# One stage in place of three: normalising, input projection and decays of a hybrid encoder block

## The chip, the cores and the metric

One NeuronCore of a Trainium2 chip runs the whole program. The metric is the device time of one execution in microseconds (us).

## The reference

One layer over 2304 tokens (2048 of a prompt and 256 of a sample, each its own sequence), width 1024, all in float32:

```python
h = rmsnorm(x, norm1_g)
proj = h @ w_in                        # 3600 columns: b, c, h (512 each), q, k, v (512 each), z (512), ab (16)
y_a = conv_mixer(bch, ...)             # b * conv3(c * h), RMS norm over groups of 64
y_b = deltanet_mixer(qkv, z, ab, ...)  # conv3 + silu on q, k, v; q and k l2-normalised;
                                       # gated delta rule in both directions, summed, gated norm
x = x + concat(y_a, y_b) @ w_o
x = x + hier_moe(rmsnorm(x, norm2_g), ...)
return rmsnorm(x, final_norm_g)
```

Of the 16 columns `ab`, eight give the log decays `g = -exp(a_log) * softplus(ab + dt_bias)` of 4 heads in 2 directions, and eight give `beta = sigmoid(ab)`. The delta rule needs the running sum of `g` within each chunk and factors made of it.

## The kernel before, in words

The program is a row of stages, each a `Block` in which every engine has its own instruction list; a stage begins when all engines have ended the one before. The stages are constants, `normalise`, `project`, `decays`, `delta`, `output`, routing, experts and `finish`. Tokens are cut into 18 tiles of 128.

**`normalise` (L196).** SP loads a tile of x (L223) into a ring of three. ScalarE squares and sums it (L239), then takes the root (L241). VectorE inverts the root (L265) and scales the tile into a second ring, `xn` (L267). TensorE transposes it in 8 pieces (L297) into one of three pairs of PSUM banks. ScalarE copies the transposed tile, rounded to float32r, into `hT_high` (L246), and VectorE writes the rest into `hT_low` (L274). Root and scaling of tile t + 1 stand ahead of the copies of tile t. GpSimd builds masks meanwhile. SP loads five small inputs at the end (L130) and waits for them.

**`project` (L309).** Weights come as 28 tiles of 1024 x 128 (7 jobs, c h b q z k v, for each of 4 groups g) into four slots (L392; c, h, b, q of the first group take slots 0 to 3). GpSimd splits each into a rounded high and a low part (L463, L465). The tokens are cut into six column chunks of 256 to 412; the product of one job with one chunk is 24 matmuls into one of six banks (L511): 8 pieces of the width, and for each high x high, high x low, low x high. ScalarE takes c and z to `side` (L591, L596) and q, k, v to `raw` (L579), VectorE gates and convolves (L670 to L692), ScalarE squares (L610, L611), GpSimd takes the low part of the squares (L470), TensorE sums them over partitions (`sums`, L529 and L530), ScalarE takes the root (L619), VectorE inverts and multiplies (L699 to L704), and SP stores to `feat` in DRAM (L409). TensorE's order is written out by hand: `opening(g)` is c and h of chunk 0; `rest(g)` is b of chunk 0, then for each later chunk c, h, `sums("b", c - 1)`, b; then z, q, k, v with the sums of q and k between. Ahead of its work SP sends six small priming DMAs, one after the other (L441), which set the semaphores of the output buffers. At the end TensorE makes the gate product `ab`: 6 chunks of 384 columns with 16 weight columns (L565), with `sums("k")` of the last chunk between the second and the third; ScalarE copies each chunk (L648) and SP stores it to `ab_rows` (L448).

**`decays` (L726).** SP loads `ab_rows` (L749). TensorE turns it in 18 small transposes (L763). VectorE and ScalarE make softplus and `g` (L785 to L792, L805 to L809), TensorE sums `g` within chunks by four f32 matmuls (L767, L768) and turns the sums (L771), ScalarE copies these rows (L812), SP stores them to `gc_rows` (L752), and ScalarE's exponentials fill `gates` (L815, L816). GpSimd clears O (L757).

**`delta` (L819).** SP loads rows of `gc_rows` (L896) and q, k, v (L903) for both directions. VectorE's `emit` adds each step's result to O (L1151), 36 times.

Of the kernel before, what the change touches and what calls it, by code (L numbers as in the profile page):

```python
# [29 lines left out]
P = 128  # L30
# [10 lines left out]
NCH = 6  # L41
CH = T // NCH
# [153 lines left out]
def normalise(nc, k, dram, hT):  # L196

    with ExitStack() as ctx:  # L200
        b = Bufs(nc, ctx, "normalise_")
        U = 3
        ring = lambda name, shape: [b.sb(f"{name}{p}", shape) for p in range(U)]
        x, xn = ring("x", [P, D]), ring("xn", [P, D])
        sq = b.sb("sq_junk", [P, D])
        ss, rt, ri = ring("ss", [P, 1]), ring("rt", [P, 1]), ring("ri", [P, 1])
        tp = [[b.ps(f"tp{p}{h}", [P, 4, P]) for h in range(2)] for p in range(U)]
        loaded = [b.sem(f"x_loaded{p}") for p in range(U)]
        summed, rooted, inverted, scaled = b.sem("x_summed"), b.sem("x_rooted"), b.sem("x_inverted"), b.sem("x_scaled")
        turned, copied = b.sem("x_turned"), [b.sem("x_copied0"), b.sem("x_copied1")]  # L210
        small, filled, selected = b.sem("small_loaded"), b.sem("masks_filled"), b.sem("masks_selected")
        block = ctx.enter_context(nc.Block())

        def through_tiles(eng, first, last, step):

            with eng.Fori(first, last) as j:
                for p in range(U):
                    step(p, j, j * U + p)

        @block.sync  # L220
        def _(sp):
            def load(p, t):
                sp.dma_start(x[p][:, :], dram["x"][bass.ds(t * P, P), :]).then_inc(loaded[p], 16)  # L223

            def reload(p, j, t):

                sp.wait_ge(scaled, t - (U - 1))
                load(p, t)

            for p in range(U):  # L230
                load(p, p)
            through_tiles(sp, 1, NT // U, reload)
            small_inputs(sp, k, dram, small)

        @block.scalar
        def _(act):
            def root(p, j, t):
                act.wait_ge(loaded[p], j * 16 + 16)
# [9 lines left out]
            def both(p, j, t):  # L248
                root((p + 1) % U, j + (p + 1) // U, t + 1)
                copy(p, t)  # L250
# [58 lines left out]
def project(nc, k, dram, hT, feat, ab_rows, lg):  # L309
# [9 lines left out]
    with ExitStack() as ctx:  # L319
# [66 lines left out]
        def _(sp):  # L386
# [49 lines left out]
            for j in "chbq":  # L436
                load(j, 0)
# [1730 lines left out]
```

## Time and profile before

| | |
|---|---|
| median of 3 runs | 2839.96 us (2837.41 to 2841.09) |
| the profiled execution | 2843.91 us, span 2842.2 us |
| TensorE, VectorE, ScalarE, GpSimd busy | 91%, 65%, 36%, 45% of the span |
| mean granted clock of TensorE | 0.952 of 2.4 GHz |
| normalising and masks | from 5.0 us to 64.2 us |
| projection, with the gate product at its end | from 65.0 to 843 us |
| decays | from 843.85 to 858.3 us |
| delta stage's first DMA | 858.67 us |

Times in rows count from the start of the span. PE is TensorE (PEld its weight loads), DVE VectorE, ACT ScalarE, POOL GpSimd, SP SyncE; a q behind a name is that engine's sequencer. In a row of the timeline stand the start, the duration, the engine, the line and the operation with out <- in, how many instructions were merged (x), and in brackets how long the engine had been idle and what released it. The granted clock is a share of 2.4 GHz: 1.00 or 0.50.

### The profile page before, as it was taken

What the parts mean: (1) busy time and instruction counts of PE and PEld (TensorE: products, weight loads), DVE (VectorE), ACT (ScalarE), POOL (GpSimd) and SP (SyncE); (2) the same over time, 40 slices, a digit from 0 to 9 for tenths busy, and PEclk for the clock granted to TensorE, in tenths of its full rate; (3) what the DMA queues carried; (4) which work ended last, traced back from release to release, by engine and by line L of the source; (5) the groups of instructions that cost most, each with busy time, mean ns of one, the idle gap of its engine ahead of it and who ended that gap; (6) DMA issues with size and microseconds to landing.
All of it is one profiled execution on the core that took longest, in us unless ns stands there. A gap on an engine that the chain in (4) does not pass through costs nothing. (4 is left out here: it accounts for less than half of the span.)

```text
span 2842.2 us, 44846 instructions
## 1 busy us (share of the span) xinstructions
PE 2593.8 (91%) x14945; PEld 2303.2 (81%) x14946; DVE 1844.0 (65%) x2201; ACT 1016.9 (36%) x2174; POOL 1274.2 (45%) x949
## 2 busy tenths in 40 slices
PE   4999999999987999999979993898999999999991
PEld 3999999999966999999868883776787878878770
DVE  6366566565645777777743326789767666687773
ACT  6155163461643433443332222322233233333323
POOL 3223212221216567667512220566656666666660
PEclk6999999999998999999989996999999999999995
DMA  4012111111114222222044444496777777887777
GB/s 164 18 61 65 43 44 58 53 60 42 48 38 120 68 60 82 63 66 78 6 158 147 147 135 185 148 375 238 236 229 235 235 231 236 271 290 230 236 265 280
DMA packets 223038, 408.14 MB, mean 144 GB/s; under 512 B 14408, under 2 KB 103736, under 8 KB 222904
## 3 DMA queue, kind: packets, MB, share of 16 engines
q1 hardware_dynamic: 207624, 350.91, 35.4%
q0 software_dynamic: 15296, 55.59, 8.1%
q8 instruction: 83, 1.36, 0.2%
q14 instruction: 35, 0.29, 0.0%
HBM read 326.01 MB, written 80.44 MB: 143 GB/s over the span
## 5 line engine op out<-in xcount | busy, mean ns | idle before, releaser
L511 PE MATMUL project_proj<-hT_high,project_w_high 128*128 128x412 f32 (+3 forms) x1392 | 472.3, 339 | 9.5 <-POOL project_w_low L465 9.0
L511 PE MATMUL project_proj<-hT_low,project_w_high 128*128 128x412 f32 (+3 forms) x1392 | 471.8, 339 | 0.0
L511 PE MATMUL project_proj<-hT_high,project_w_low 128*128 128x412 f32 (+3 forms) x1392 | 471.8, 339 | 0.0
L1913 PE MATMUL experts_h<-experts_w_high,experts_xT_high 128*128 x832 | 338.8, 407 | 20.6 <-DVE experts_w_low L1813 12.5
L1813 DVE TENSOR_TENSOR experts_w_low<-experts_w_whole,experts_w_high 128x2048 fp32r<-128x2048 f32 x128 | 335.0, 2617 | 4.4
L1913 PE MATMUL experts_h<-experts_w_low,experts_xT_high 128*128 x832 | 333.7, 401 | 0.0
L1913 PE MATMUL experts_h<-experts_w_high,experts_xT_low 128*128 x832 | 328.7, 395 | 0.0
L470 POOL TENSOR_TENSOR project_squares_low<-project_squares_whole,project_squares_high 128x410 fp32r<-128x410 f32 (+1 forms) x72 | 75.6, 1050 | 507.1 <-ACT project_squares_high L611 506.8
L1811 DVE CAST experts_w_high<-experts_w_whole 128x2048 fp32r<-128x2048 f32 x128 | 197.8, 1545 | 114.4 <-DMA experts_w_whole<-in_w_dram 114.1
L511 PEld LDWEIGHTS project_proj<-hT_high,project_w_high 128*128 128x128 f32 (+1 forms) x1392 | 259.4, 186 | 14.8 <-POOL project_w_low L465 9.4
L511 PEld LDWEIGHTS project_proj<-hT_low,project_w_high 128*128 128x128 f32 (+1 forms) x1392 | 259.4, 186 | 4.4
L511 PEld LDWEIGHTS project_proj<-hT_high,project_w_low 128*128 128x128 f32 (+1 forms) x1392 | 259.3, 186 | 4.5
L1913 PEld LDWEIGHTS experts_h<-experts_w_high,experts_xT_high 128*128 128x128 f32 x832 | 157.9, 190 | 61.4 <-issue 22.8
L699 DVE RECIPROCAL lg<-lg 128x410 f32<-128x410 f32 (+2 forms) x72 | 183.7, 2552 | 12.6 <-ACT lg L619 10.4
L1913 PEld LDWEIGHTS experts_h<-experts_w_high,experts_xT_low 128*128 128x128 f32 x832 | 158.0, 190 | 39.6
L930 POOL TENSOR_TENSOR delta_M<-delta_lt,lvl 128x512 f32<-128x512 f32 x144 | 187.4, 1333 | 0.0
L1913 PEld LDWEIGHTS experts_h<-experts_w_low,experts_xT_high 128*128 128x128 f32 x832 | 158.5, 191 | 33.7
L1934 PE MATMUL experts_ye<-experts_w_high,experts_gT_high 128*128 128x512 f32 x416 | 169.6, 408 | 15.5 <-POOL experts_gT_low L1872 9.8
L1861 POOL DMA_INDIRECT x_rows<-experts_yout,idx x52 | 115.8, 2228 | 130.1 <-ACT experts_yout L1991 126.6
L1006 ACT ACTIVATE delta_X<-delta_prep 128x512 f32<-128x512 f32 (+1 forms) x144 | 78.1, 543 | 249.8 <-PE delta_prep L1019 221.0
L1826 DVE CAST experts_w_high<-experts_w_whole 128x2048 fp32r<-128x2048 f32 x64 | 86.7, 1355 | 123.6 <-PE experts_ye L1934 123.6
L1934 PE MATMUL experts_ye<-experts_w_low,experts_gT_high 128*128 x416 | 166.6, 400 | 0.0
(302 smaller groups left out, 5516.3 us busy)
## 6 DMA issues: line engine op xcount, KB each, us to landing
experts_w_whole<-in_w_dram SPq DMA_DIRECT2D x128, 1024.0 KB, 8.8
experts_w_whole<-in_w_dram SPq DMA_DIRECT2D x32, 2048.0 KB, 14.1
delta_qkv<-feat SPq DMA_DIRECT2D x36, 768.0 KB, 4.8
project_w_whole<-in_w_tiles_dram SPq DMA_DIRECT2D x28, 512.0 KB, 3.7
feat<-project_out SPq DMA_DIRECT2D x48, 205.0 KB, 2.0
x_rows<-output_x SPq DMA_DIRECT2D x19, 512.0 KB, 6.4
xn_rows<-output_xn SPq DMA_DIRECT2D x19, 512.0 KB, 6.5
normalise_x<-in_x_dram SPq DMA_DIRECT2D x18, 512.0 KB, 3.2
```

Of the source, the lines that this page charges most:

```text
L470: pool.tensor_tensor(sq_low[:, 0:cols], sq[:, 0:cols], sq_high[:, 0:cols].bitcast(F32), ALU.subtract).then_inc(sq_split, 1)
L511: r = pe.matmul(dst, w[s][:, kt, 0:m], x[:, kt, lo:hi], start=kt == 0 and i == 0, stop=kt == KD - 1 and i == 2)
L699: dve.reciprocal(r, r).then_inc(inverted, 1)
L930: pool.tensor_tensor(v["M"][:, l], v["lt"][:, :, :], bcast(k["lvl"][:, d, l, :], HEADS, 1), ALU.mult).then_inc(e["M_set"], 1)
L1006: act.activation(v["X"][late, :, early], v["A"][1][late, :, early], ACT.Copy).then_inc(e["X_set"], 1)
L1811: dve.tensor_copy(high, loaded).then_inc(e["w_high_set"], 1)
L1813: m = dve.tensor_tensor(low, loaded, high.bitcast(F32), ALU.subtract)
L1826: dve.tensor_copy(w2_high[:, :, cols], w2_whole[:, p, :, cols]).then_inc(e["w2_high_set"], 1)
L1861: pool.indirect_dma_start(out=x2_rows[:, :], out_offset=bass.IndirectOffsetOnAxis(ap=y_ix, axis=0), in_=yo[:, :], in_offset=None, compute_ ...
L1913: m = pe.matmul(out[:, :], x[p][:, kt, :], w, start=kt == 0 and i == 0, stop=kt == KD - 1 and i == 2)
L1934: m = pe.matmul(Y[n][:, :], g[:, c, :], w, start=c == 0 and i == 0, stop=c == FF // P - 1 and i == 2)
```

## The change

`normalise`, `project` and `decays` become one block, `project`.

- Tiles of x come into one ring of four and are scaled in place; a buffer is loaded again when its tile is transposed. Two pairs of banks hold transposes in place of three. `w_ab` is loaded behind the first four tiles, then the five small inputs, for which SP waits before tile 4; the weights of c and h are loaded behind tile 8, b's behind the transposes of tile 15.
- The gate product is made in 9 groups of 256 columns, group n behind the transposes of tile 2n + 3 (the last two at the end), staged by ScalarE and turned by TensorE straight into PSUM. `ab_rows` is gone.
- The decays' work stands behind the first products on each engine's list: TensorE's sums of `g` behind h, and the transposes of them behind b. Banks 4 and 5 and the two norm banks are released by ScalarE's last reads of them.
- The weights of slots 2 and 3 share their place with the front's buffers. q's weights are loaded when the gates are made and the rows are stored.
- In `delta`, the first of the two directions that reaches a tile copies into O, and O is not cleared.
- `gates` lies in the memory of `lg`, and the norms have a buffer of their own.

```diff
-def normalise(nc, k, dram, hT):
...
-def project(nc, k, dram, hT, feat, ab_rows, lg):
+def project(nc, k, dram, hT, feat, gates, gc_rows, lg):
...
+        weights(2)
+        with ExitStack() as front:
...
+            x[0], x[1] = (f.sb(f"x{p}", [P, D]) for p in (0, 1))
...
+        weights(2)
+        constants(nc, k, dram)
...
+        tp = [[bank[2 * p + h][:, :].rearrange("p (c t) -> p c t", c=4) for h in range(2)] for p in range(2)]
+        pab = bank[4][:, 0:NT * 4 * HEADS]
+        pg = [nbank[d][:, 0:2 * NT * HEADS].rearrange("p (n t h) -> p n t h", n=2, t=NT) for d in range(2)]
+        pr = [bank[5 - d][0:NT * HEADS, 0:P] for d in range(2)]
...
-            for j in "chbq":
-                load(j, 0)
...
+            for t in range(NT):
+                if t >= XR:
+                    sp.wait_ge(x_turned, 2 * (t - XR) + 2)
+                load_x(t)
+                if t == XR - 1:
+                    sp.dma_start(ab_whole[:, :, :], dram["w_ab"]).then_inc(ab_loaded, 16)
+                    small_inputs(sp, k, dram, small)
+                if t == 2 * XR:
+                    load("c", 0)
+                    load("h", 0)
+            sp.wait_ge(x_turned, 2 * (NT - 2))
+            load("b", 0)
+            sp.wait_ge(x_turned, 2 * NT)
+            sp.wait_ge(ab_ready, GROUPS)
             for sem in stored + side_stored:
                 sp.dma_start(primer[:, :], dram["conv_a_norm_g"]).then_inc(sem, 16)
                 sp.wait_ge(sem, 16)
+            for d in range(2):
+                sp.wait_ge(free[5 - d], 1)
+                sp.dma_start(gc_rows[d].rearrange("t (h c) -> (t h) c", h=HEADS), rows[:, d, :]).then_inc(rows_stored, 16)
+            sp.wait_ge(gates_set, 2)
+            sp.wait_ge(rows_stored, 32)
+            load("q", 0)
...
+            masks(pool, k, filled, selected)
             for i, j in enumerate("chbq"):
                 split(j, 0, i + 1)
...
+            def turn(t):
+                pe.wait_ge(x_scaled, t + 1)
+                for h in range(2):
+                    if t >= 2:
+                        pe.wait_ge(x_low, 2 * (t - 2) + (h + 1))
...
+            def gate_product(n):
+                lo, hi = n * AG, (n + 1) * AG
+                pe.wait_ge(ab_split, 2)
+                pe.wait_ge(x_low, 4 * n + 4)
+                if n >= 2:
+                    pe.wait_ge(ab_set, n - 1)
...
+            for t in range(NT):
+                turn(t)
+                if t % 2 and t >= 3:
+                    n = (t - 3) // 2
+                    gate_product(n)
+                    if n:
+                        turn_gates(n - 1)
+            gate_product(GROUPS - 1)
+            turn_gates(GROUPS - 2)
+            job("c", 0, 0)
+            turn_gates(GROUPS - 1)
+            job("h", 0, 0)
+            gate_sums()
+            job("b", 0, 0)
+            turn_sums()
             with pe.Fori(0, G - 1) as g:
                 rest(g)
-                opening(g + 1)
+                job("c", 0, g + 1)
+                job("h", 0, g + 1)
                 sums("k", NC - 1, g)
+                job("b", 0, g + 1)
             rest(G - 1)
-            pe.wait_ge(w_split[3], G + 1)
-            for c in range(NCH):
-                if c == 2:
-                    sums("k", NC - 1, G - 1)
-                pe.wait_ge(free[c], G * (UNITS // 6) + 1)
-                product(bank[c][0:16, 0:CH], 3, 16, c * CH, (c + 1) * CH).then_inc(ready[c], 1)
+            sums("k", NC - 1, G - 1)
...
+            def stage_gates(n):
+                act.wait_ge(ab_ready, n + 1)
+                if n >= 2:
+                    act.wait_ge(ab_turned, n - 1)
+                act.activation(ab_stage[n % 2][:, :], nbank[n % 2][0:16, 0:AG], ACT.Copy).then_inc(ab_set, 1)
+
+            root(0)
+            for t in range(NT):
+                if t + 1 < NT:
+                    root(t + 1)
+                copy(t)
+                if t % 2 == 0 and t >= 4:
+                    stage_gates(t // 2 - 2)
...
+            for d in range(2):
+                act.wait_ge(gc_turned, d + 1)
+                act.activation(rows[:, d, :], pr[d], ACT.Copy).then_inc(free[5 - d], 1)
+            for d in range(2):
+                act.wait_ge(tail_set, d + 1)
+                act.activation(gates[:, d, :, 4:8], tail[:, d], ACT.Exp).then_inc(gates_set, 1)
+            for d in range(2):
+                act.activation(gates[:, d, :, 8:12], pg[d][:, 1], ACT.Exp).then_inc(nfree[d], 1)
...
-def decays(nc, k, ab_rows, gates, gc_rows, O):
...
-                dve.tensor_tensor(out, v["B"][0][:, :, :], out, ALU.add).then_inc(e["o_added"], 1)
+                if (c, d) < (other, 1 - d):
+                    dve.tensor_copy(out, v["B"][0][:, :, :]).then_inc(e["o_added"], 1)
+                else:
+                    dve.tensor_tensor(out, v["B"][0][:, :, :], out, ALU.add).then_inc(e["o_added"], 1)
```

## Rows read from the trace of the kernel before

**Rows 1.** Windows: PE, PEld, DVE, ACT, POOL busy (count), granted clock, DMA share, GB/s.

```profile
20.00:40.00 20.00, 13.60 (x56) 10.98 (x56) 18.45 (x29) 17.00 (x35) 9.30 (x28) 0.50 0.54 189
...
91.00:261.00 170.00, 170.00 (x971) 169.61 (x970) 98.56 (x111) 76.08 (x132) 34.47 (x27) 1.00 0.15 48
...
823.00:842.00 19.00, 17.61 (x101) 9.45 (x99) 3.30 (x2) 4.54 (x8) 0.00 (x0) 1.00 0.06 18
```

**Rows 2.** Timeline, end of the projection to the delta stage's first DMA.

```profile
818.06 1.07 POOL L470 TENSOR_TENSOR project_squares_low<-project_squares_whole,project_squares_high 128x410 fp32r<-128x410 f32 x1 [4.80 <-ACT project_squares_high L611]
819.90 0.59 DVE L704 TENSOR_TENSOR project_out<-project_out,lg 128x409 f32<-128x409 f32 x1
...
823.90 1.28 ACT L619 ACT_TABLE_LOAD   x1 [4.06 <-PE project_nsum L530]
825.84 2.72 DVE L699 RECIPROCAL lg<-lg 128x409 f32<-128x409 f32 x1 [5.35 <-ACT lg L619]
829.58 11.94 SPq L448 DMA_DIRECT2D ab_rows<-project_side  x6
...
843.85 0.30 SPq L749 DMA_DIRECT2D decays_abT<-ab_rows  x1
...
858.67 0.83 SPq L896 DMA_DIRECT2D delta_row<-gc_rows  x2
```

**Rows 3.** Timeline, TensorE's and VectorE's first work in the projection.

```profile
71.88 0.71 PE L511 MATMUL project_proj<-hT_high,project_w_high 128*128 128x410 f32 x1 [9.00 <-POOL project_w_low L465]
...
78.15 0.34 PE L511 MATMUL project_proj<-hT_high,project_w_high 128*128 128x410 f32 x1
...
83.94 0.58 DVE L670 TENSOR_TENSOR project_raw<-project_proj,project_side 128x410 f32<-128x410 f32 x1 [17.05 <-PE project_proj L511]
```

**Rows 4.** Timeline, TensorE's transposes of tiles 0 to 3.

```profile
12.61 3.67 PE L297 MATMUL normalise_tp<-ident,normalise_xn 128*128 128x128 f32 x16 [12.61 <-DVE normalise_xn L267]
...
18.40 1.10 PE L297 MATMUL normalise_tp<-ident,normalise_xn 128*128 128x128 f32 x8 [2.12 <-DVE normalise_xn L267]
...
21.07 1.97 PE L297 MATMUL normalise_tp<-ident,normalise_xn 128*128 128x128 f32 x8 [1.58 <-DVE normalise_xn L267]
```

**Rows 5.** Timeline, one tile of the normalising stage on ScalarE and VectorE.

```profile
49.08 1.05 ACT L239 ACTIVATE normalise_sq_junk<-normalise_x 128x1024 f32<-128x1024 f32 x1
...
50.25 0.30 ACT L241 ACTIVATE normalise_rt<-normalise_ss,eps 128x1 f32<-128x1 f32 x1
...
50.78 1.28 DVE L267 SCALAR_TENSOR_TENSOR normalise_xn<-normalise_x,normalise_ri,g 128x1024 f32<-128x1024 f32 x1
...
51.69 0.60 ACT L246 ACTIVATE hT_high<-normalise_tp 128x512 f32 x1 [0.26 <-PE normalise_tp L297]
51.98 1.28 DVE L274 TENSOR_TENSOR hT_low<-normalise_tp,hT_high 128x512 f32 x2
```

**Rows 6.** Timeline, the decay stage's chain.

```profile
848.91 0.31 DVE L785 TENSOR_TENSOR decays_ab_x<-decays_pab,dtb 128x144 f32<-128x144 f32 x1 [19.74 <-PE decays_pab L763]
...
853.41 0.70 PE L767 MATMUL decays_pg<-decays_ab_g,tri 128*128 128x72 f32 x2 [4.54 <-DVE decays_ab_g L792]
...
855.18 0.96 PE L771 MATMUL decays_pr<-ident,decays_ab_gc 128*72 128x128 f32 x2
...
858.05 0.25 ACT L815 ACTIVATE gates<-decays_ab_tail 128x72 f32<-128x72 f32 x1
```

**Rows 7.** Priming DMAs and the split of q (timeline); landing of weights (DMA issues).

```profile
66.80 14.09 SPq L441 DMA_DIRECT2D project_primer<-in_conv_a_norm_g_dram  x6
...
78.64 1.04 POOL L463 CAST project_w_high<-project_w_whole 128x1024 fp32r<-128x1024 f32 x1
...
79.75 2.38 POOL L465 TENSOR_TENSOR project_w_low<-project_w_whole,project_w_high 128x1024 fp32r<-128x1024 f32 x1
...
project_w_whole<-in_w_tiles_dram SPq DMA_DIRECT2D x28, 512.0 KB, 3.7
```

**Rows 8.** One line, L1151: durations, first and last start, form.

```profile
L1151 DVE TENSOR_TENSOR O<-delta_scan,O x36: 681/684/692, 921.6 to 1438.3; 128x512 f32<-128x512 f32 x36
```

More of the change, by code:

```diff
@@ L321, in project, with weights @@
         hT_high, hT_low = hT
-        whole, low = over(nc, b, [f"w{s}" for s in range(4)], [P, KD, P])
-        high = [b.sb(f"w{s}_high", [P, KD, P], F32R) for s in range(4)]
+        XR, AG = 4, 2 * P
+        whole, low, high = [], [], []
+        def weights(n):
+            for s in range(len(whole), len(whole) + n):
+                (w,), (l,) = over(nc, b, (f"w{s}",), [P, KD, P])
+                whole.append(w)
+                low.append(l)
+                high.append(b.sb(f"w{s}_high", [P, KD, P], F32R))
+        weights(2)
+        with ExitStack() as front:
+            f = Bufs(nc, front, "normalise_")
+            x = [None] * 2 + [f.sb(f"x{p}", [P, D]) for p in (2, 3)]
+            ss, rt, ri = ([f.sb(f"{n}{p}", [P, 1]) for p in range(XR)] for n in ("ss", "rt", "ri"))
+            ab_stage = [f.sb(f"ab_stage{p}", [16, AG]) for p in range(2)]
+            ab_x, ab_nx = f.sb("ab_x", [P, NT, 16]), f.sb("ab_nx", [P, NT, 16])
+            rate = f.sb("rate", [P, 2 * HEADS])
+            gg, gc, tail = (f.sb(n, [P, 2, NT, HEADS]) for n in ("ab_g", "ab_gc", "ab_tail"))
+            rows = f.sb("gc_rows", [NT * HEADS, 2, P])
+            f.sb("rest", [P, 82])
+            x[0], x[1] = (f.sb(f"x{p}", [P, D]) for p in (0, 1))
+            k["g1"] = f.sb("g1", [P, D])
+            (ab_whole,), (ab_low,) = over(nc, f, ("ab",), [P, KD, 16])
+            ab_high = f.sb("ab_high", [P, KD, 16], F32R)
+        weights(2)
+        constants(nc, k, dram)
         ring = lambda name, n: [b.sb(f"{name}{i}", [P, CW]) for i in range(n)]
@@ L425, in iteration @@
                         load("b", g + 1, ("v", g))
-                    if c == NC - 1 and not more:
-                        computed(sp, "q", NC - 1, g)
-                        sp.dma_start(whole[3][:, :, 0:16], dram["w_ab"]).then_inc(w_loaded[3], 16)
                     store(*behind(c), g)
@@ L489, in iteration @@
                     squares_low("q", c, g)
-                    if c == NC - 1:
-                        if more:
-                            split("h", g + 1, g * 7 + 9)
-                        else:
-                            split_gates()
+                    if c == NC - 1 and more:
+                        split("h", g + 1, g * 7 + 9)
                     squares_low("k", c, g)
@@ L1149, in emit @@
                 wait_if_any(dve, E[1 - d]["o_added"], c)
+                other = next(n for n in range(NT) if tile(1 - d, n) == tile(d, c))
                 out = O[:, bass.ds(tile(d, c), 1), :].rearrange("p a (h c) -> p (a h) c", h=HEADS)
[L1151 removed]
+                if (c, d) < (other, 1 - d):
+                    dve.tensor_copy(out, v["B"][0][:, :, :]).then_inc(e["o_added"], 1)
+                else:
+                    dve.tensor_tensor(out, v["B"][0][:, :, :], out, ALU.add).then_inc(e["o_added"], 1)
             def clear_state(c):
```

309 lines of the change are left out of this document (108 added, 201 removed).

## The prediction

> **What bounds the kernel now.** I read the page first (busy shares and the 40 slices), then the windows of the stages that the change touches, then the timeline at their seams. The page shows TensorE busy for 91% of the span, with its first slice at 4 tenths, where the tiles are normalised. While tiles are normalised, VectorE (18.5 of 20 us) and ScalarE (17.0) set the pace, 2.64 us of VectorE a tile,, and 56 transposes in 20 us are 7 tiles, so 2.86 us a tile, with TensorE at half clock. In the projection TensorE never waits: 971 matmuls in 170.0 us at full clock, 0.175 us each; the gate product's 384-column matmuls behind it go at the same pace (101 records in 17.6 us) [rows 1]. So a microsecond taken from the serial seams, or from TensorE inside the projection, comes off the end; one taken from VectorE or ScalarE there does not.
>
> I make the sum against the profiled execution: 2842.2 us of span, 2843.9 us with what lies around it, which is 0.14% above the median of 2839.96. The difference found goes onto the median. About 0.2%, 5.7 us, is what a measurement can tell from no change.
>
> **The end of the projection and the decays: 29.4 us less.** Now the last k norm waits behind two gate chunks: the root's table load starts at 823.90, the reciprocal at 825.84; then come six stores until 841.5, the barrier, a load at 843.85, and the delta stage issues its first DMA at 858.67 [rows 2]. After the change `sums("k")` follows the last projection at once. Its squares were ready at 819.1, and the root must wait for the q norm, which ends at 820.5 [rows 2]. From there: table load 1.3, root 0.7, reciprocal 2.7, multiply 0.6 give 825.8; store issue 0.3, landing about 2 and a barrier of 1.1 (841.5 plus a landing of 1.3 to 843.85) give 829.3 for the delta stage's first DMA. That is 858.67 - 829.3 = 29.4. In it are the gate product (144 matmuls x 0.175 = 25.3, of which some 5 covered the k norm) and the whole decay stage (14.8). GpSimd's clearing of O goes as well; it ran beside the decays and costs nothing either way.
>
> **The start: 0.4 us more.** The first product now starts at 71.88, and its first 18 matmuls take 6.3 us to 78.15 at half clock; the other 30 of c and h take 0.188 each until VectorE picks h up at 83.94 [rows 3]. Counted back at full clock (48 x 0.188 from 83.8), the projection as it is now equals one that starts warm at 74.8.
> When can the new one start? Transposes of a tile take 1.97 us for 8 at half clock and 1.10 at full; without some 0.25 of latency that is 0.213 and 0.11 to 0.12 each. Tile 3 is turned from 21.07 on [rows 4], so product 0 starts near 22.8. A gate matmul of 256 columns scales from 0.34 (410 columns at half clock; 18 in 6.3 us) to 0.212, and from the 0.175 of 384 columns, less 128 columns at 2.4 GHz, to 0.122. Twenty-four of them are 5.1 or 2.9 us.
> A pair of tiles then needs of TensorE 16 x 0.213 + 5.1 + 0.4 (two small transposes and waits) = 8.9 us at half clock, or 1.9 + 2.9 + 0.2 = 5.0 at full. ScalarE needs 2 x (1.17 from square to root + 0.30 + 2 x 0.60) + 0.5 for the staging copy and handovers = 5.9; VectorE, 1.28 to scale and 1.28 for both low halves and a small reciprocal, 5.3 [rows 1, 5]. At half clock TensorE would be fully busy, and a fully busy TensorE got its full clock back within 6.3 us [rows 3]. So I expect product 0 at half clock, then one pair at 8.9 and six at ScalarE's 5.9, 6.3 us on average. If the clock falls back for a second pair it is 6.8; only two pairs of banks are left and each product stands between two tiles' transposes, so TensorE will have gaps in which it may. 22.8 + 5.1 + 7 x 6.3 + 3.1 (product 8) = 75.1; 0.1 later the c product starts warm. Against 74.8 this is +0.4. Bounds: 25.7 + 7 x 5.9 + 3.1 = 70.1 with full clock from tile 3; 78.6 with pairs of 6.8. The split of `w_ab` on VectorE (about 0.6) and SP's five small loads, now ahead of tile 4's load, end while tile 3 is worked on, and cost 0 to 1; GpSimd's splits of c and h beside VectorE cost 0 to 1; I take 0.3 for both together and cancel it against the delta stage's term below.
>
> The Trainium skill, "TensorE: Matmul & The Clock Gate", Part 4, says of transposes on TensorE that the full clock does not engage for them, as they do not count as busy in the same way. By that rule the normalise stage would stay at half clock except around the products. The trace does not agree in full: 16 transposes without a pause from 12.61 took 0.23 each, and the next 8 at 18.40 took 0.14 each [rows 4].
>
> **The decays inside the projection: 4.7 us more.** Call the start of product c T0. On TensorE: the last small transposes 0.3; the wait for the decays' first half. That chain takes 4.5 now, from 848.91 to 853.41 [rows 6], and starts at T0 + 5.0, so it ends at T0 + 9.5 when h is done at T0 + 9.2: 0.3. Four f32 sums take 1.8 now at half clock (853.41 to 855.18) [rows 6], 0.9 at full; two transposes 0.3. Together 1.8.
> Then a wait that the diff makes: q's weights lie where the front's buffers lay, so `load("q", 0)` stands behind the gates and the stored rows, and GpSimd splits c, h, b, q in that order before it makes any `squares_low`. Chain: c, h, b and the above end at T0 + 15.3; rows copied 15.9, then a table load and the exps, as from 855.9 to 858.3 now [rows 6], at 18.0, rows landed 18.2, q's load 3.5 (median landing 3.7) until 21.8, split 1.04 + 2.38 until 25.3, the first squares 1.07 until 26.4 [rows 2, 7]. TensorE reaches `sums("b", 0)` after five products, 22.5, plus 1.8 = T0 + 24.3. It waits 2.1 us. Nothing shows that wait today, as q is split at 82.1, 15 us ahead of its use [rows 7]. After such a pause the clock may fall for a stretch: 0 (the pause is too short) to 1.7 (18 matmuls at half clock cost 2.9, shorter stretches less); I take 0.8. Sum 1.8 + 2.1 + 0.8 = 4.7, bounds 2.5 and 8.
> ScalarE's first copy of c comes at T0 + 18.3 instead of at once, but six banks hold c, h, b, c1 and h1, so TensorE does not feel it; b1 does need bank 5, freed at 15.9. SP's six priming DMAs (14.1 us in a row now) [rows 7] end at T0 + 14, before the rows are there, and are hidden; with 4 us more they would hold q's load back.
>
> **The delta stage: 0.3 less.** 18 of 36 adds of 0.68 us [rows 8] become copies; between 0 and 0.06 each is 0 to 1.1.
>
> Sum: -29.4 + 0.4 + 4.7 + 0.3 - 0.3 = -24.3. Predicted median 2839.96 - 24.3 = 2815.7.
>
> **Rivals.**
> A. The clock is full from tile 3 on, and stays so through the wait. T0 = 70.1, 4.6 before the 74.8 with the same 0.1; no clock loss later: -29.4 - 4.6 + 3.9 = -30.1, so 2809.9. For it: transposes did reach full clock once [rows 4]. Against: at tile 3 the clock was half.
> B. The wait at the first sums is long. Each link of its chain is taken at its median; a late load of q or late exps lengthen it one for one, and nothing else is behind it. With 10 us more: 2825.7. For it: the chain crosses all five queues. Against: each link is a row of now.
> C. The clock stays half while tiles are normalised. For it: TensorE was busy for 13.6 of 20 us there and stayed at half [rows 1]. Against: that was 68%, and at half clock the new work leaves no idle. 22.8 + 5.1 + 7 x 8.9 + 5.3 = 95.5, then 2.9 for a cold first product: 20.7 + 2.9 + 4.7 - 29.4 = -1.1, so 2838.9. The rule on transposes named above leads here.
> D. Slower: C, and the pair becomes a chain. Two bank pairs in place of three let a tile's transposes start only when VectorE has emptied the banks of two tiles before, and the product stands in between; what of a tile is then not overlapped is a high copy and a low copy of each half and the handovers, some 1.7 us a pair: 10.6 a pair, T0 = 107.4, +10.8, so 2850.8. It decides from about 9.1 us a pair on (no gain left), and is slower by over 0.2% from 9.9 on. Against: with three bank pairs now, TensorE waits for VectorE's scaling, never for banks.
>
> **Chances.** Forecast 0.57, A 0.20, B 0.15, C 0.05, D 0.03. The forecast's own range is 2809 to 2823 (the bounds of T0 and of the decays' term). With A and B whole the range is 2806 to 2829, leaving out C, D and the tails. Faster by over 0.2%: forecast, A, B, 0.92. Within: C, 0.05. Slower: D, 0.03.
>
> **What would show it.** Right: the delta stage's first DMA about 9 us after the last k norm's table load begins; product c starting near 75 with full clock; full clock by about 30 us; TensorE waiting about 2 us for GpSimd's `squares_low` once, near T0 + 24. Wrong: half clock in the windows from 30 to 70 (C); pairs over 6.8 us; a wait of over 4 us at the first sums (B); TensorE idle inside the projection anywhere else.

## The result, and the profile after

The changed kernel takes 2828.47 us (median of 6 runs, 2826.91 to 2833.03); the kernel before took 2838.94 us beside it (6 runs, 2837.41 to 2841.09). The ratio is 0.9965, with a 95% interval of 0.9952 to 0.9978: 10 us faster, where 24.3 were forecast. The sign was right and the size was not.

The profiled execution took 2826.92 us, with a span of 2825.2. The difference of the two profiled spans is 17.0 us, but that of the medians is 10.5: the profiled execution of before was 5.0 us above its median (2843.91 against 2838.94), that of after 1.5 below (2826.92 against 2828.47). All of the 17 lies ahead of the delta stage: its first DMA moved from 858.67 [rows 2] to 841.42, by 17.25, and the rest of the program took 1983.8 us against 1983.5.

**The end did what was forecast.** The timeline of the changed kernel, from the last product of the projection to the delta stage's first DMA:

```profile
830.95 1.05 POOL L409 TENSOR_TENSOR project_squares_low<-project_squares_whole,project_squares_high 128x410 fp32r<-128x410 f32 x1 [6.04 <-ACT project_squares_high L587]
832.05 0.46 PE L460 MATMUL project_nsum<-project_squares_high,ones 128*128 128x410 f32 x1 [4.13 <-POOL project_squares_low L409]
...
832.80 1.28 ACT L595 ACT_TABLE_LOAD   x1
834.09 0.60 ACT L595 ACTIVATE project_norms<-project_nsum,eps 128x409 f32<-128x409 f32 x1
834.73 2.71 DVE L766 RECIPROCAL project_norms<-project_norms 128x409 f32<-128x409 f32 x1 [1.35 <-ACT project_norms L595]
837.48 0.59 DVE L771 TENSOR_TENSOR project_out<-project_out,project_norms 128x409 f32<-128x409 f32 x1
841.42 0.80 SPq L870 DMA_DIRECT2D delta_row<-gc_rows  x2
```

From the table load to the delta stage's DMA are 8.6 us; 8.8 were forecast. A point that both kernels have is the end of the last `squares_low`: 819.13 before (818.06 + 1.07, [rows 2]) and 832.00 now. From there to the DMA it took 39.5 us and now takes 9.4, so the end term is -30.1 (forecast -29.4). The same two numbers show that the projection now ends 12.9 us *later* than before. That is where the gain went.

**The start.** Windows of the changed kernel, of 20 to 60 us (PE, PEld, DVE, ACT, POOL busy, granted clock, DMA share, GB/s), against [rows 1]:

```profile
20.00:40.00 20.00, 17.50 (x124) 14.27 (x124) 17.94 (x25) 14.24 (x32) 16.35 (x32) 0.83 0.59 212
40.00:60.00 20.00, 16.38 (x136) 13.26 (x134) 18.69 (x27) 16.22 (x37) 1.20 (x1) 1.00 0.46 159
```

The clock is at the full 2.4 GHz most of the time, where it was at 1.2 GHz before, though TensorE now issues twice as many instructions (124 against 56). VectorE is at the same 18 us of 20. Product c begins at 72.95 in this profile, 2.3 us ahead of the forecast's 75.2.

**The first sums.** The timeline of the changed kernel around `sums("b", 0)`:

```profile
92.04 0.52 ACT L567 ACTIVATE project_side<-project_proj 128x410 f32<-128x410 f32 x1
...
94.05 1.04 POOL L402 CAST project_w_high<-project_w_whole 128x1024 fp32r<-128x1024 f32 x1 [25.95 <-DMA project_w_whole<-in_w_tiles_dram]
94.15 1.38 DVE L749 SCALAR_TENSOR_TENSOR project_out<-project_raw,cw_mix,project_out 128x409 f32<-128x409 f32 x1 [0.17 <-DVE project_out L747]
95.17 2.61 POOL L404 TENSOR_TENSOR project_w_low<-project_w_whole,project_w_high 128x1024 fp32r<-128x1024 f32 x1
95.69 2.52 DVE L751 SCALAR_TENSOR_TENSOR project_out<-project_raw,cw_mix,project_out 128x409 f32<-128x409 f32 x1 [0.17 <-DVE project_out L749]
...
98.87 0.55 ACT L586 ACTIVATE project_squares_whole<-project_out 128x410 f32<-128x410 f32 x1 [5.35 <-DVE project_out L759]
...
99.92 1.46 POOL L409 TENSOR_TENSOR project_squares_low<-project_squares_whole,project_squares_high 128x410 fp32r<-128x410 f32 x1 [2.15 <-ACT project_squares_high L587]
...
101.52 0.45 PE L460 MATMUL project_nsum<-project_squares_high,group 128*128 128x410 f32 x1 [4.10 <-POOL project_squares_low L409]
```

TensorE came there 24.5 us after product c's start (forecast 24.3) and waited 4.1 us (forecast 2.1); then the granted clock was half for 3.4 us, which costs 1.7. The split of q's weights was over 24.8 us after the start (forecast 25.3), so that link was right. But GpSimd did not go on to the squares: it waited another 2.15 us, for ScalarE. ScalarE's squares waited 5.35 us for VectorE, whose two taps (L749, L751) took 1.38 and 2.52 us; undisturbed they take 0.65 each, as a run below shows. Each tap ends 0.43 us after one of GpSimd's two operations ends (95.09 and 97.78), as if it had stood still while GpSimd worked. The Trainium skill, "SBUF — State Buffer", section "Who interferes with whom", says that a VectorE instruction with two inputs in SBUF contends with a GpSimd instruction that reads SBUF, for ports that one of them holds at a time. The trace agrees, in these two rows.

**The projection's loop.** TensorE's waits between 130 and 815 us, which both kernels spend in the projection: first the kernel before, then the changed one (engine, line, what ended the wait: us, times, longest):

```profile
PE project_nsum L529 <- POOL project_squares_low L470: 2.6, 3, 1.0
PE project_proj L511 <- issue: 0.3, 1, 0.3
```

```profile
PE project_proj L442 <- issue: 6.1, 4, 3.0
PE project_nsum L460 <- POOL project_squares_low L409: 1.0, 1, 1.0
```

And the work done in that window, before and after:

```profile
130.00:815.00 685.00, 681.95 (x3856) 678.62 (x3855) 425.95 (x460) 310.86 (x531) 156.28 (x118) 1.00 0.15 52
```

```profile
130.00:815.00 685.00, 677.82 (x3819) 674.45 (x3817) 419.21 (x455) 311.91 (x525) 154.67 (x115) 1.00 0.15 51
```

Thirty-seven matmuls fewer in the same time: at 685 / 3856 = 0.178 us each, TensorE lost 6.6 us there. This loss had no term in the sum. It lies at two places, the two times that TensorE jumps back to the head of its loop over the groups. TensorE's timeline at the first:

```profile
278.53 0.45 PE L442 MATMUL project_proj<-hT_high,project_w_high 128*128 128x412 f32 x1 [0.22 <-issue]
278.82 0.35 PE L442 MATMUL project_proj<-hT_low,project_w_high 128*128 128x412 f32 x1
279.01 0.35 PE L442 MATMUL project_proj<-hT_high,project_w_low 128*128 128x412 f32 x1
282.36 0.46 PE L442 MATMUL project_proj<-hT_high,project_w_high 128*128 128x412 f32 x1 [3.00 <-issue]
...
283.26 0.55 PE L442 MATMUL project_proj<-hT_low,project_w_high 128*128 128x412 f32 x1
```

Three matmuls, then 3.0 us in which it waits for nothing that the profile shows ("issue"); soon after, a matmul takes 0.55 us, at half clock. The second jump shows three matmuls and 2.6 us. In the kernel before, the same place shows 0.32 us at the jump and nothing behind it:

```profile
268.25 0.45 PE L511 MATMUL project_proj<-hT_high,project_w_high 128*128 128x410 f32 x1 [0.32 <-issue]
268.54 0.35 PE L511 MATMUL project_proj<-hT_low,project_w_high 128*128 128x410 f32 x1
268.73 0.35 PE L511 MATMUL project_proj<-hT_high,project_w_low 128*128 128x410 f32 x1
```

The trace also has DMA records of the queue that brings instructions (q8 on the page): each brings 16384 bytes. Those near the jump (start in us, us taken):

```
before: 265.46 1.02   268.64 0.88   287.01 0.93
after:  275.94 1.03   279.96 0.88   283.40 0.95
```

The jump's own instruction holds the sequencer for 3.5 us in both, from 264.5 and from 274.9, under work that is queued ahead. In the kernel before two loads come with it, and the third 18 us later. In the changed one three come in a row, and TensorE goes on 1.5 us after the second has landed (279.96 + 0.88 to 282.36). The diff changes nothing in the loop's jump, but it changes how many instructions TensorE's list holds ahead of the loop's head, and so where that head lies in a block of 16 KB.

### The profile page after: what moved, and what is told of

It is laid out like the page before. It is cut to its first block and busy times, and to the rows that moved or that the text cites. A ratio compares the mean times of both kernels' runs of the same rounds, so it can differ in the third digit from the quotient of the medians.

```text
span 2825.2 us, 44693 instructions
## 1 busy us (share of the span) xinstructions
PE 2584.0 (91%) x15017; PEld 2300.7 (81%) x15018; DVE 1849.7 (65%) x2203; ACT 1026.3 (36%) x2186; POOL 1270.6 (45%) x946
## 5 line engine op out<-in xcount | busy, mean ns | idle before, releaser
L442 PE MATMUL project_proj<-hT_high,project_w_high 128*128 128x412 f32 (+2 forms) x1344 | 457.2, 340 | 6.1 <-issue 6.1
L442 PE MATMUL project_proj<-hT_low,project_w_high 128*128 128x412 f32 (+2 forms) x1344 | 456.4, 340 | 0.0
L442 PE MATMUL project_proj<-hT_high,project_w_low 128*128 128x412 f32 (+2 forms) x1344 | 456.2, 339 | 0.0
L1891 PE MATMUL experts_h<-experts_w_high,experts_xT_high 128*128 x832 | 338.7, 407 | 20.4 <-DVE experts_w_low L1791 12.5
L442 PEld LDWEIGHTS project_proj<-hT_high,project_w_high 128*128 128x128 f32 x1344 | 255.3, 190 | 8.2 <-issue 7.5
L442 PEld LDWEIGHTS project_proj<-hT_high,project_w_low 128*128 128x128 f32 x1344 | 255.4, 190 | 0.7
L442 PEld LDWEIGHTS project_proj<-hT_low,project_w_high 128*128 128x128 f32 x1344 | 255.3, 190 | 0.6
L766 DVE RECIPROCAL project_norms<-project_norms 128x410 f32<-128x410 f32 (+2 forms) x72 | 183.7, 2552 | 12.5 <-ACT project_norms L595 10.3
```

The source lines that it names most:

```text
L442: r = pe.matmul(dst, w[s][:, kt, 0:m], x[:, kt, lo:hi], start=kt == 0 and i == 0, stop=kt == KD - 1 and i == 2)
L766: dve.reciprocal(r, r).then_inc(inverted, 1)
L1891: m = pe.matmul(out[:, :], x[p][:, kt, :], w, start=kt == 0 and i == 0, stop=kt == KD - 1 and i == 2)
```

## The experiments

The theories. **L**: the two pauses come from where the loop's head lies: a few instructions behind it the block ends, the next block is asked for only after the jump, and no work is queued to cover its coming. **C**: the first sums wait for GpSimd's split of q and for what that split does to VectorE. **H**: the gate products between the tiles are hidden. **V**: what the profiled spans differ by beyond the medians lies in the projection. Each expectation names its rivals.

### Where the loop's head lies

**e1_shift60**: the changed kernel with 60 increments of an unused semaphore at the head of TensorE's list. TensorE has nothing to do there until the first tile is scaled, 12.5 us in. (The 60 last until 13.9, but product c starts at 76.5, as with 36, where it is 76.4.)

```diff
+        filler = b.sem("filler")
...
+            for _ in range(60):
+                pe.sem_inc(filler, 1)
             for t in range(NT):
                 turn(t)
```

> The changed kernel with 60 increments of an unused semaphore at the start of TensorE's list, where it idles from 5.1 to 12.8 us anyway. Nothing else moves but the place of TensorE's code: the head of its projection loop stood some 10 instructions before the end of a 256-instruction block of code (the DMA queue that loads instructions moves 16 KB at a time), and stands some 200 before it now. Theory L (layout): in the changed kernel TensorE pauses 3.4 and 3.0 us one matmul group after each jump back because the next block is fetched with nothing queued, and each pause costs another 1.7 by a fall of the clock. Both pauses go, 0.5 to 0.7 us at the jump itself stay, and 7 to 9 us are gained: about 2820.5 beside 2828.5. Rival Q: the pauses belong to the change (what stands at the loop's head waits for a bank or a DMA), they stay at 3 us, and the time stays within 1.5 of the changed kernel's.

Measured: 2822.14 us (5 runs), ratio 0.9935 (0.9921 to 0.9948). TensorE's waits from 130 to 815 us:

```profile
PE project_nsum L461 <- POOL project_squares_low L410: 2.3, 3, 1.0
PE project_proj L443 <- issue: 0.9, 2, 0.6
```

The pauses are gone, and the window holds 3855 matmuls again. Sixty instructions more made the kernel faster, by some 8 us by the ratios. In this profile not all of it is the loop's: GpSimd's split of q began 0.2 us behind VectorE's first tap and not ahead of it, the wait at the first sums was 2.2 us in place of 4.1, and no half clock followed. The next runs don't have that.

**e9_shift36**, **e10_shift4**, **e11_shift16**: the same with 36, 4 and 16 increments.

> The changed kernel with 36 increments of an unused semaphore at the head of TensorE's list, where e1_shift60 had 60. Theory L (the pauses after the loop's jump come from where its head lies in a block of 256 instructions, close ahead of the block's end): 36 increments carry the head over the end as 60 do, so the two pauses of 3.0 and 3.4 us and the half clock behind them are gone, gaps of at most 1 us are left at the jumps, and the time is that of e1_shift60: ratio to the kernel before 0.9925 to 0.995. Rival T (it is the later start, or the increments as such, that took the pauses away in e1_shift60): with 36 the pauses shrink by about 36/60, to 1.2 to 1.5 us.

> The same with 4 increments. Theory L: the head is still ahead of the block's end, by 4 instructions less, so both pauses stay, at 3.0 us or a little more each, with half clock behind them. Rival T (any added instruction or any shift of the start changes the pauses): they shrink or go.

> The same with 16 increments, between the two. Theory L: the edge is sharp. Either the head is still ahead of the block's end and both pauses are full (3 us or more), or it is past it and both are gone (gaps under 1 us); my count puts the end some 10 instructions behind the head, which would make them gone, but the count may be off by some ten. Rival S (the pause shrinks steadily as the head moves): pauses of 1.5 to 2.5 us.

Measured: with 36, 2823.21 us (4 runs), ratio 0.9925 (0.9908 to 0.9942); with 16, one run of 2824.40; with 4, one run of 2832.66; the kernel before beside them 2842.02. The wait at the first sums was 4.1 us in all three. Windows of 130 to 815 us, with 4, 16 and 36 increments:

```profile
130.00:815.00 685.00, 676.78 (x3806) 673.43 (x3805) 416.36 (x454) 307.41 (x518) 153.85 (x114) 0.99 0.15 51
```

```profile
130.00:815.00 685.00, 681.79 (x3855) 678.43 (x3854) 423.12 (x459) 312.59 (x526) 154.55 (x115) 1.00 0.15 52
```

```profile
130.00:815.00 685.00, 681.34 (x3853) 678.01 (x3852) 423.31 (x459) 312.76 (x526) 154.65 (x115) 1.00 0.15 52
```

The edge is sharp, and between 4 and 16: 3806 matmuls with 4, 3855 with 16, 3853 with 36. With 4, the pause also moved. TensorE's timeline of e10_shift4 at the first jump:

```profile
281.36 0.45 PE L443 MATMUL project_proj<-hT_high,project_w_high 128*128 128x412 f32 x1 [0.48 <-issue]
284.94 0.45 PE L443 MATMUL project_proj<-hT_low,project_w_high 128*128 128x412 f32 x1 [3.14 <-issue]
```

One matmul now gets out ahead of the pause where three did: two fewer, and each is two instructions (a weight load and the multiply), so four instructions less for four put in. That is a fixed place in the list, as L says. A rival of timing, or of increments as such, gives neither the edge nor this.

With the pauses gone, TensorE's later waits for `squares_low` are longer: 2.3 to 2.4 us in the window with 16, 36 and 60 increments, where the changed kernel has 1.0. The pauses had covered part of them.

**e5_before_misplaced**: the other way round, the kernel *before* with its loop's head moved close ahead of a block's end. Four rounds of the normalising loop are written out for TensorE, and 30 increments added.

```diff
+            for _ in range(30):
+                pe.sem_inc(filler, 1)
...
-            through_tiles(pe, 1, NT // U, turn)
+            for j in range(1, 5):
+                for p in range(U):
+                    turn(p, j, j * U + p)
+            through_tiles(pe, 5, NT // U, turn)
```

> The kernel before once more with its projection loop's head moved, this time nearly without increments (each had cost TensorE 0.15 us, so that the 74 at the start of the projection held the first product back by 8.7 us): four rounds of the normalising loop are written out for TensorE, and 30 increments stand where it idles until 12.6 us. The head stands 13 instructions nearer to the end of its 256-instruction block than in the last attempt, where pauses of 1.2 and 2.0 us followed 2.2 us behind the jumps. Theory L: pauses of 3 to 3.4 us follow about 1 us behind both jumps, the clock falls after each, and the time is 6 to 9 us above the kernel before; the first product starts near 72 as before. Rival Q: no pause above 1.3 us at the jumps, and the time within 2 us of the kernel before.

Measured: 2846.51 us (11 runs) beside 2840.02, ratio 1.0022 (1.0013 to 1.0032): some 6 us slower, and its first product does not start later (71.2 us against 71.88). TensorE's timeline at its first jump:

```profile
266.77 0.45 PE L517 MATMUL project_proj<-hT_high,project_w_high 128*128 128x410 f32 x1 [0.22 <-issue]
270.09 0.35 PE L517 MATMUL project_proj<-hT_low,project_w_high 128*128 128x410 f32 x1 [2.87 <-issue]
```

The same picture, put into a kernel that didn't have it, with 3822 matmuls in the window, 34 fewer than before, or 6.0 us.

**e2_before_shifted** was an earlier try at this, with 162 increments; its time settles nothing, but its trace does.

```diff
+            for _ in range(80):
+                pe.sem_inc(filler, 1)
...
+            for p in range(U):
+                turn(p, 1, U + p)
-            through_tiles(pe, 1, NT // U, turn)
+            through_tiles(pe, 2, NT // U, turn)
...
+            for _ in range(74):
+                pe.sem_inc(filler, 1)
```

> The kernel before, with TensorE's code moved so that its projection loop's head stands at the same place in its 256-instruction block as in the changed kernel: the second round of the normalising loop written out for TensorE, and 162 increments of an unused semaphore where TensorE idles (constants, start of normalising, start of the projection). Theory L: pauses of about 3 us now follow both jumps back near 268 and 454 us, the clock falls after each, and the time grows by 7 to 9 us, from 2839 to about 2847. Rival Q: no such pause, the time stays within 2 us of 2839.

Measured: 2848.66 us (7 runs), ratio 1.003 (1.0019 to 1.0041). The increments took 0.15 us each, and nothing covered all of them. The 88 ahead of the first transposes put these at 16.95 us in place of 12.61, and the 74 at the start of the projection came on top: the first product began at 80.55 in place of 71.88. These 8.7 us are nearly all of the 9.6 by which the delta stage's first DMA moved, so the time tells nothing for or against L. The expected pauses of 3 us with half clock did not come either. TensorE's timeline at the first jump:

```profile
277.90 0.35 PE L524 MATMUL project_proj<-hT_high,project_w_low 128*128 128x410 f32 x1
279.13 0.45 PE L524 MATMUL project_proj<-hT_high,project_w_high 128*128 128x410 f32 x1 [0.88 <-issue]
```

Nine matmuls get out here ahead of the pause, at both jumps, and it is 0.9 and 1.6 us long, without half clock behind it. (The 1.2 and 2.0 in the expectation of e5_before_misplaced count from the start of one matmul to the next.) Seven profiles show the pause, at 14 jumps: both of the changed kernel, e2, e3, e4, e5 and e10. In each kernel the number of matmuls ahead of it is the same at both jumps: 1 in e5 and e10, 9 here, 3 in the others. And TensorE always goes on 1.2 to 1.6 us after the second load has landed, though these loads took from 0.88 to 1.53 us. As L reads it, the pause is what is left of the next block's coming when the matmuls ahead of the block's end are through: with more of them it is shorter, and the edge is sharp only on the side where the head passes the end. The wait for the load itself is inferred from these times.

### The first sums

**e3_q_split_late**: in the changed kernel, GpSimd splits q behind the first `squares_low`, in every group.

```diff
                 for c in range(NC - 1):
                     squares_low("b", c, g)
+                    if c == 0:
+                        split("q", g, g * 7 + 4)
...
-            for i, j in enumerate("chbq"):
+            for i, j in enumerate("chb"):
```

> The changed kernel, with GpSimd's split of q's weights behind the first low part of the squares instead of ahead of it, in each group. Theory C: the wait of 4.1 us before the first sums comes from ScalarE's late first copy of c (decays) and, for 2.6 of it, from VectorE's second and third convolution taps (1.38 and 2.52 us beside GpSimd's split, 0.65 alone); with the split later the taps take 0.65, the wait falls to 1 to 1.5 us, the clock does not fall behind it, and 4 to 5 us are gained: about 2824. Rival S: the taps are slow for another reason, or the sums wait for the q split by order alone; then the taps stay slow and the wait stays at 3 us or more.

Measured: 2826.79 us (5 runs), ratio 0.9947 (0.9933 to 0.9961), about 5 us less than the two ratios of the changed kernel give. The timeline of this kernel at the first sums:

```profile
98.42 0.65 DVE L750 SCALAR_TENSOR_TENSOR project_out<-project_raw,cw_mix,project_out 128x409 f32<-128x409 f32 x1 [0.17 <-DVE project_out L748]
99.23 0.65 DVE L752 SCALAR_TENSOR_TENSOR project_out<-project_raw,cw_mix,project_out 128x409 f32<-128x409 f32 x1 [0.17 <-DVE project_out L750]
...
101.60 1.05 POOL L409 TENSOR_TENSOR project_squares_low<-project_squares_whole,project_squares_high 128x410 fp32r<-128x410 f32 x1 [30.84 <-ACT project_squares_high L588]
...
102.78 0.45 PE L461 MATMUL project_nsum<-project_squares_high,group 128*128 128x410 f32 x1 [1.09 <-POOL project_squares_low L409]
```

The taps take 0.65 us each, the wait falls from 4.1 to 1.1, and no half clock follows. So 3.0 of the 4.1 us were the split's, by what it did to VectorE. The 1.1 that stay are put down to ScalarE's late first copy of c, which stands behind the decays' exponentials; no run moved it. The later waits for `squares_low` (1.0 us in the changed kernel, 2.6 before) are gone too; q's split no longer stands ahead of the first of them in any group. The pauses at the jumps stay (3.0 and 3.3 us).

### The start

**e4_products_behind**: the changed kernel with its nine gate products, and ScalarE's copies of them, behind all transposes.

```diff
             for t in range(NT):
                 turn(t)
-                if t % 2 and t >= 3:
-                    n = (t - 3) // 2
-                    gate_product(n)
-                    if n:
-                        turn_gates(n - 1)
-            gate_product(GROUPS - 1)
-            turn_gates(GROUPS - 2)
+            for n in range(GROUPS):
+                gate_product(n)
+                if n:
+                    turn_gates(n - 1)
...
```

> The changed kernel, with the nine gate products behind all transposes instead of between them. Theory H: between the tiles they cost little, since TensorE idled there; behind them they cost their own 9 x 3.0 us and a cold start of 2, the tiles' pace goes back from some 3.0 to 2.86 us, so the first projection product starts near 92 instead of 73, and the time is 17 to 19 us longer: about 2846. Rival P: the products slow the tiles by as much as they take, and the time stays within 3 us of the changed kernel's.

Measured: 2848.67 us (11 runs), ratio 1.0026 (1.0017 to 1.0035), about 18 us more than the changed kernel. Its windows from 20 to 65 us:

```profile
20.00:65.00 45.00, 30.77 (x127) 24.70 (x128) 42.46 (x61) 35.98 (x72) 22.44 (x35) 0.50 0.51 176
```

With nothing between the tiles the clock stays half, as in the kernel before, and product c starts at 92.6 instead of some 76.5. The products between the tiles are hidden, and they hold the clock up.

### How much of a difference is the profile's own

**e7_before_again** and **e8_after_again**: both kernels unchanged, profiled and timed once more.

> The kernel before, unchanged, for a second profile: its median lies 3 to 5 us below the one profiled execution that the sum was made against. Theory V: the stages behind the projection take the same in every profile (1983 to 1984 us), and the difference lies in the projection, between 80 and 815 us, as a few pauses of TensorE. Rival: it lies behind the projection, where the experts' clock falls differ from run to run.

> The changed kernel, unchanged, on the same chip as the three above and for a second profile. Expected a ratio of 0.9965 with its interval again, pauses of 3.4 and 3.0 us behind the jumps, a wait of 3 to 4.5 us before the first sums, and a first projection product between 73 and 77, by how often the clock falls while tiles are normalised.

Measured: ratio 1.0000 (0.9991 to 1.0009) and 0.9962 (0.9949 to 0.9976), with spans of 2836.6 and 2827.1 us. V is refuted. The kernel before again took 1978.9 us from the delta stage's first DMA to the end, where the first profile has 1983.5; that is nearly all of the 5.6 us between its two spans, and it lies in the delta stage, in how often the clock fell there (twice more in the first profile, at 993 and 1426 us, and for 30.7 us at its start where the second has 27.3). The projection is the same in both (3855 and 3856 matmuls in the window). The changed kernel again had product c at 76.53, not 72.95: the clock fell three times while tiles were normalised, in place of twice. In the eight profiles of kernels with that front, e4_products_behind apart, product c starts between 72.95 and 77.74, and the first profile is the earliest by 2.5 us.

### Both repairs

**e6_shift_and_late_q**: the edits of e1_shift60 and e3_q_split_late together.

> The changed kernel with both repairs: 60 increments on TensorE ahead of the first transposes and GpSimd's split of q behind the first squares. If the two losses are separate (layout 8, contention 2 to 5), the time is 2817 to 2820 beside 2822 with the shift alone, a ratio of 0.992 to 0.993 to the kernel before. If the clock falls in the front decide instead, it lands within 1 us of the shift alone.

Measured: 2813.16 us (4 runs, 2810.93 to 2815.57), ratio 0.9901 (0.9886 to 0.9916): 27 us less than the kernel before, 16 less than the change. Its waits from 130 to 815 us, and its window:

```profile
PE project_proj L444 <- issue: 0.5, 2, 0.3
```

```profile
130.00:815.00 685.00, 684.45 (x3873) 682.07 (x3872) 421.56 (x462) 317.81 (x534) 156.00 (x116) 1.00 0.15 52
```

It is 4 us below the expected 2817 to 2820. Some 3 us of that are the later waits for `squares_low`, which the expectation had left out: they are gone, and the window holds 3873 matmuls, 17 more than the kernel before (3.0 us) and 18 more than with the increments alone. It beats both kernels.

## Why the prediction was right or wrong

The terms, forecast beside measured, for the move of the delta stage's first DMA. The first profile of the change and the second are both set against the profile of before (858.67):

| term | forecast | first profile | second | e6 |
|---|---|---|---|---|
| end of projection, decays | -29.4 | -30.1 | -29.7 | -29.8 |
| start of product c, against the warm 74.8 | +0.4 | -1.9 | +1.7 | +2.4 |
| decays in TensorE's list | +1.8 | +1.9 | +1.9 | +1.9 |
| wait at the first sums | +2.1 | +4.1 | +4.2 | +1.1 |
| half clock behind that wait | +0.8 | +1.7 | +3.4 | 0 |
| rest of the projection, by matmuls in the window | 0 | +6.6 | +5.7 | -3.0 |
| sum | -24.3 | -17.7 | -12.8 | -27.4 |
| measured | | -17.25 | -12.9 | -27.3 |

(The end term is 39.5 us less the time from the last `squares_low` to that DMA: 9.4, 9.8 and 9.7 us. Half clock costs half of its stretch, 3.4, 6.8 and 0 us. The forecast's sum has the delta stage's -0.3 and the +0.3 cancelled against it. Each sum is within 0.5 us of what was measured.)

- **The end was right**, to 0.3 to 0.7 us, and its chain step by step.
- **The step that failed is the one that put TensorE's whole loss inside the projection down to the decays' own term and gave the loop nothing.** The prediction took from [rows 1] that TensorE never waits in the projection (from 130 to 815 us it does, 2.6 us for `squares_low` and 0.3 at a jump), left the projection's loop out of the sum, and wrote that "TensorE idle inside the projection anywhere else" would prove it wrong. It did: 5.7 to 6.6 us, by the pauses behind the loop's two jumps (3.0 and 2.6 us in the first profile, 3.0 and 3.2 in the second) and the half clock after them. The runs with 4, 16 and 36 increments, and the pause made in the kernel before, show that the cause is where the head of the loop lies in TensorE's list, which the change moved. No row of the profile of before shows that pause; what could have been read there is that the kernel jumps twice, with 0.3 us at the jump, and that the change rewrites what stands ahead of it in the same list. The row that was read, 91 to 261 us, ends ahead of the first jump at 268. That the coming of the next block is what TensorE waits for is inferred, from its going on 1.2 to 1.6 us behind the second load at all 14 jumps and from the place being fixed; that the place decides is shown. The Trainium skill, "Runtime: NRT & Kernel Launch", section "Instruction fetch mechanics", says that instructions come in blocks of 16 KiB, 256 instructions each, that going on into the next block is mostly hidden, and that a taken branch breaks the prefetch. The trace agrees: 16384 bytes a load, no such pause inside the loop, pauses behind the jump.
- **The wait at the first sums was mis-sized.** It was forecast in its place, to 0.2 us, with 2.1 us, and measured 4.1. The link was another: not the split standing ahead of the squares on GpSimd, but the split slowing VectorE's taps beside it, and ScalarE's late copy. With the half clock behind it the decays' whole term is 7.7 in the first profile, where 4.7 and at most 8 were forecast; in the second it is 9.5, past that bound. The prediction had costed GpSimd's splits beside VectorE at 0 to 1 us, at the start only.
- **The start was right in kind**: full clock while tiles are normalised, with falls between, product c inside 70.1 to 78.6 in all eight profiles of that front, and mostly about 1.3 us later than 75.2 (six of the eight lie from 76.4 to 77.7). Rival C (half clock throughout) did not come; the start of e4_products_behind, with clock 0.50, shows what it would have looked like. Transposes alone stayed at half clock from 20 us on [rows 1]; with products of 256 columns between them they ran at full clock for most of that stretch.
- **Rivals.** The time is close to rival B's 2825.7, but by another mechanism: B's wait of 10 us more at the first sums did not come, and less than half of what is missing lies there. A, C and D did not come.
- **The delta stage**: the 18 copies take 0.684 us each, the same as the 18 adds, so this term is 0 and not up to 1.1. From the stage's first DMA on, profiles of the kernel before and its variants took 1978.9 to 1983.5 us, those of the changed kernel and its variants 1981.1 to 1984.1. Whether the change costs a microsecond there stays open: it is less than one kernel's profiles differ by.

Of the 13.8 us between the forecast -24.3 and the medians' -10.5, the second profile puts 5.7 into the loop's jumps, 4.8 into the decays, 1.3 into the start and -0.3 into the end. The remaining 2.3 are near the 2.4 that its delta stage and later ones took longer than in the second profile of the kernel before (1981.3 against 1978.9), which is the open point above.

## What to carry to other kernels

Where a change adds or removes instructions ahead of a loop on the engine that bounds the kernel, compare that engine behind every jump, before and after: a few instructions of difference were worth 6 to 8 us here, in either direction, and 16 increments of an unused semaphore repaired it. Count matmuls in one long window that both kernels spend in the same work; it shows a loss that no single wait does. And where an operation of GpSimd moves beside one of VectorE's that a sum waits for, price the pair by a row in which they meet, not each by its own.

## What the runs showed of the hardware that was not expected

- Behind a jump of TensorE's sequencer, work stopped for 2.3 to 3.4 us when one or three matmuls got out ahead of the pause, for 0.9 to 1.6 when nine did, and not at all in the other layouts, where the jump itself shows at most 0.7. Twelve instructions' difference (4 increments or 16) turned it on and off. As L reads it, what counts is how far the loop's head lies ahead of the end of its 16 KB block.
- An increment of a semaphore took 0.15 us in TensorE's list, not much less than a full-clock matmul of 384 columns (0.175).
- VectorE's tap of two SBUF inputs took 0.65 us alone and 1.38 or 2.52 beside an operation of GpSimd, ending 0.43 us after it each time. Where the first tap began ahead of GpSimd's operation (e1_shift60), they took 0.65 and 1.17 instead, and GpSimd's cast took 1.31 in place of 1.04.
- The record of the granted clock can miss a stretch. The profile of e7_before_again shows 1.00 from 20 to 60 us, yet the transposes of a tile take 1.97 us, as at half clock [rows 4]:

```profile
20.00:40.00 20.00, 13.95 (x57) 10.99 (x56) 18.36 (x29) 17.30 (x36) 9.01 (x28) 1.00 0.54 190
```

```profile
20.90 1.97 PE L297 MATMUL normalise_tp<-ident,normalise_xn 128*128 128x128 f32 x8 [0.71 <-DVE normalise_xn L267]
```

Read the pace of a piece of work that both kernels have beside the clock's record.
